# Memory input's buffer as the home of two expert chunks, whole-line down weights for all but two pairs, output from two queues

### What is the reference?

```python
h = rmsnorm(x, g_mix); proj = h @ w_in
merged = sum over b of sigmoid(gate_b) * (mixer_b(proj) @ w_branch[b])   # attention, pooling, SSD
x = x + merged @ w_mix_out
x = x + mem_cross_attention(rmsnorm(x, g_xattn), rmsnorm(mem, g_mem), w_xq, w_xkv, w_xo)
h = rmsnorm(x, g_moe)                      # router: one group of four, two experts in it, weights comb
for e in range(16):                        # w_exp_gate, w_exp_up: 1024 x 512, w_exp_down: 512 x 1024
    a = silu(h @ w_gate[e]) * (h @ w_up[e])
    y = y + comb[:, e:e + 1] * (a @ w_down[e])
return rmsnorm(x + y, g_final)
```

### Which lines change?

Three things. The memory input's buffer `hm` (two chunks' worth) becomes the home of two expert chunks, which are issued with the MIXED ones, right behind the trunk's two `mv` chunks; two homes in `ah1` and `al1` leave the ring in their place, where `rows_hi` (which stood in `hm`) now lies, and the squares' throw-away output moves from `hm` to `gain_b` and `toep`. The ring stays at 38 homes. `WHOLE` takes in pairs 0 and 1, so that only pairs 6 and 7 load their down weights in halves. And of the four output pieces ScalarE now scales one and VectorE three; SyncE stores two, and ScalarE's own queue the other two.

```diff
-MIXED = 4
+MIXED = 6
...
-WHOLE = range(2, PAIRS - 2)
+WHOLE = range(PAIRS - 2)
...
-        squares = [hm[:, j // 2, 512 * (j % 2):512 * (j % 2) + 512] for j in range(4)]
+        squares = [u[:, 512 * j:512 * j + 512] for u in (gain_b, toep[:, :, :].rearrange("p h n -> p (h n)")) for j in range(2)]
...
-        rows_hi, rows_lo = over_("hm", "rows_hi", [P, T, D], F32R), over_("big", "rows_lo", [P, T, D], F32R)
+        rows_hi, rows_lo = over_("ah1", "rows_hi", [P, T, D], F32R, skip=4 * CH), over_("big", "rows_lo", [P, T, D], F32R)
...
-        HOMES += [(u[:, 1, :], "m1") for u in (ah1_raw, al1_raw)]
+        HOMES += [(hm[:, t, :], "mem_cols") for t in range(T)]
+        HOMES += [(al1_raw[:, 1, :], "m1")]
         HOMES += [(raw[:, j, :], f"raw{j}") for j in range(RAW - 1)]
-        HOMES += [(ah1_raw[:, 0, :], "scores"), (al1_raw[:, 0, :], "scores"), (flat(qT), "scores")]
+        HOMES += [(ah1_raw[:, 0, :], "scores"), (flat(qT), "scores")]
...
             for t in range(T):
-                for half, ready in ((1, s_("final_rows")), (0, s_("final_rows_act"))):
-                    c = slice(512 * half, 512 * half + 512)
-                    sp.wait_ge(ready, t + 1)
-                    sp.dma_start(out[0, P * t:P * t + P, c], scaled[:, t, c]).then_inc(stored, 16)
+                sp.wait_ge(s_("final_rows"), t + 1)
+                sp.dma_start(out[0, P * t:P * t + P, 512:1024], scaled[:, t, 512:1024]).then_inc(stored, 16)
...
-            for t in range(T):
-                act.activation(scaled[:, t, 0:512], fin_rows[:, t, :], ACT.Copy, scale=rs[:, t:t + 1]).then_inc(s_("final_rows_act"), 1)
+            act.activation(scaled[:, 0, 0:512], fin_rows[:, 0, :], ACT.Copy, scale=rs[:, 0:1]).then_inc(s_("final_rows_act"), 1)
+            for t, ready, count_ in ((0, s_("final_rows_act"), 1), (1, s_("final_rows"), T + 1)):
+                act.wait_ge(ready, count_)
+                act.dma_start(out[0, P * t:P * t + P, 0:512], scaled[:, t, 0:512]).then_inc(stored, 16)
...
             for t in range(T):
                 dve.tensor_scalar(scaled[:, t, 512:1024], fin_half(t), rs[:, t:t + 1], None, ALU.mult).then_inc(s_("final_rows"), 1)
+            dve.tensor_scalar(scaled[:, 1, 0:512], fin_rows[:, 1, :], rs[:, 1:2], None, ALU.mult).then_inc(s_("final_rows"), 1)
```

More of the change, by code:

```diff
@@ L624, in half_squares @@
                     act.wait_ge(ready, base + T * half + t + 1)
-                    junk = squares[T * half + t]
-                    d_mean(x[:, t, 512 * half:512 * half + 512], ss4[:, T * half + t:T * half + t + 1], junk, s_("x_squares"))
+                    d_mean(x[:, t, 512 * half:512 * half + 512], ss4[:, T * half + t:T * half + t + 1], squares[T * half + t], s_("x_squares"))
             def hi_of(dst, src, done, scale=1.0):
```

### What does the profiler show before the change?

The page is one execution under the profiler, slowest core; times in us unless marked ns, Lnnn a source line. Parts: engine busy times, 40 slices in busy tenths (PEclk is TensorE's granted clock), DMA queues, the critical chain, the costliest instruction groups (busy, mean ns, idle before and its releaser), DMA issues.

```text
span 493.1 us, 7009 instructions
## 1 busy us (share of the span) xinstructions
PE 481.1 (98%) x2708; PEld 326.6 (66%) x2708; DVE 256.9 (52%) x496; ACT 192.8 (39%) x341; POOL 15.7 (3%) x30
## 2 busy tenths in 40 slices
PE   9999999999999999999999999999999999999992
PEld 8998998788888888888997534433443344433341
DVE  3784799888788689986675531112121111111113
ACT  4645566466626565455675212111111121111113
POOL 1000000000120000000100000000000000000000
PEclk9999999999999999999999999999999999999997
DMA  7887676453356648999799999999999999999992
GB/s 259 292 303 236 196 254 193 128 187 102 109 181 192 178 129 275 321 318 344 240 345 397 399 398 407 402 409 409 410 408 406 410 410 409 410 408 399 396 349 91
DMA packets 64202, 149.28 MB, mean 303 GB/s; under 512 B 8806, under 2 KB 15140, under 8 KB 64164
## 3 DMA queue, kind: packets, MB, share of 16 engines
q1 hardware_dynamic: 64148, 148.76, 83.3%
q10 hardware_dynamic: 16, 0.00, 0.0%
HBM read 147.69 MB, written 1.05 MB: 302 GB/s over the span
## 4 chain that ended last, share of the span: by engine, by line
PE 54%; issue 44%; DVE 0%; ACT 0%; POOL 0%; POOLq 0%; ACTq 0%
PE bank L1593 15%; PE bank L1594 15%; PE bank L1595 15%; PE bank L1616 1%; PE bank L1604 1%; PE bank L1720 1%; PE bank L1743 1%; PE bank L1716 1%; PE bank L1625 0%; PE bank L1912 0%; PE bank L1872 0%; PE bank L1841 0%; PE bank L1881 0%; PE bank L1848 0%; PE bank L1840 0%
## 5 line engine op out<-in xcount | busy, mean ns | idle before, releaser
L1010 DVE TENSOR_TENSOR wl<-raw,wh 128x1024 fp32r<-128x1024 f32 (+1 forms) x78 | 91.9, 1195 | 24.2 <-ACT wh L629 22.9
L629 ACT ACTIVATE wh<-raw 128x1024 fp32r<-128x1024 f32 (+2 forms) x81 | 81.7, 1025 | 57.4 <-PE bank L1595 43.2
L1593 PE MATMUL bank<-wh,ah 128*128 128x512 f32 (+2 forms) x248 | 95.1, 383 | 0.1
L1594 PE MATMUL bank<-wl,ah 128*128 128x512 f32 (+2 forms) x248 | 93.3, 376 | 0.0
L1595 PE MATMUL bank<-wh,al 128*128 128x512 f32 (+2 forms) x248 | 93.3, 376 | 0.0
L1593 PEld LDWEIGHTS bank<-wh,ah 128*128 128x128 f32 x248 | 46.7, 188 | 9.0 <-DVE wl L1010 0.5
L1595 PEld LDWEIGHTS bank<-wh,al 128*128 128x128 f32 x248 | 46.6, 188 | 8.6
L1594 PEld LDWEIGHTS bank<-wl,ah 128*128 128x128 f32 x248 | 46.7, 188 | 7.8
L1593 PE MATMUL bank<-ah,wh 128*128 128x256 f32 x160 | 45.7, 286 | 0.1
L1594 PE MATMUL bank<-al,wh 128*128 128x256 f32 x160 | 45.2, 283 | 0.0
L1595 PE MATMUL bank<-ah,wl 128*128 128x256 f32 x160 | 45.2, 283 | 0.0
(11 more groups left out here) (408 smaller groups left out, 897.3 us busy)
## 6 DMA issues: line engine op xcount, KB each, us to landing
raw<-in_w_in SPq DMA_DIRECT2D x47, 512.0 KB, 5.0
gates<-in_w_exp_down SPq DMA_DIRECT2D x13, 512.0 KB, 11.3
raw<-in_w_branch SPq DMA_DIRECT2D x12, 512.0 KB, 4.2
wh_raw<-in_w_exp_up SPq DMA_DIRECT2D x12, 512.0 KB, 13.3
raw<-in_w_exp_up SPq DMA_DIRECT2D x11, 512.0 KB, 15.0
wl_raw<-in_w_exp_gate SPq DMA_DIRECT2D x11, 512.0 KB, 12.5
gates<-in_w_exp_gate SPq DMA_DIRECT2D x9, 512.0 KB, 13.4
wl_raw<-in_w_exp_down SPq DMA_DIRECT2D x9, 512.0 KB, 13.9
```

Of the source, the lines that this page charges most:

```text
L629: act.activation(dst, src, ACT.Copy, scale=scale).then_inc(done, 1)
L1010: dve.tensor_tensor(wl[:, n % RING, 0:sz], raw[:, n % RING, 0:sz], wh[:, n % RING, 0:sz].bitcast(F32), ALU.subtract)\
L1593: pe.matmul(dst, st[0], mv[0], start=start, stop=False, skip_group_check=True)
L1594: pe.matmul(dst, st[0], mv[1], start=False, stop=False, skip_group_check=True)
```

### What were the times without the change?

| | before |
|---|---|
| time, median of 3 runs | 494.92 us |
| time of the profiled execution, its span | 494.85 us, 493.1 us |
| TensorE busy | 481.1 us (98%) |
| VectorE, ScalarE busy | 256.9 us (52%), 192.8 us (39%) |
| moved by DMA | 149.28 MB, mean 303 GB/s |
| DMA packets under 2 KB, under 8 KB, all | 15140, 64164, 64202 |

### Faster or slower?

The edit cost 1.7% of the run time.

| | before | after |
|---|---|---|
| time, median | 494.94 us (494.88 to 494.97, 4 runs) | 503.44 us (503.02 to 504.74, 4 runs) |
| ratio | | 1.0167, 95% interval 1.0151 to 1.0183 |
| profiled execution, its span | 494.85 us, 493.1 us | 504.74 us, 503.0 us |
| TensorE busy | 481.1 us (98%) | 482.4 us (96%) |
| moved by DMA | 149.28 MB, 303 GB/s | 149.28 MB, 297 GB/s |

The change makes the kernel 8.5 us slower. The same bytes are moved, in 2048 fewer packets, and TensorE's busy time hardly differs. The profiled execution is the slowest of the four and lies 1.3 us above the median, so its 9.9 us against the profile of before are a little more than the change costs.

A forecast was written before the change was run, and what follows sets the result against it. From about 250 to 480 us the kernel was taken as bound by the experts' weight loads, with the output a chain behind. Gains of 1.0, 1.0 and 1.2 us summed to 3.2 us, giving 491.7 us, range 490.3 to 493.3 us.

The forecast's parts named there:

- the second term: Down weights of pairs 0 and 1: 4 KB lines load 16 chunks in 20.6 in place of 21.9 us, gain 1.0 us.
- The early chunks: At 240 to 246 us: two chunks issued some 7 us earlier gain one chunk, partly lost again: 1.0 us.
- the strongest way to a loss: Cross-attention waits for `xo` loads behind the two chunks; homes free some 2.6 us later, about 496.5 us; slower 0.05.
- The output: At the end: four store issues, 2.90 us in a row, take about 1.45 on two queues; gain 1.2 us.

### Why was the prediction wrong?

The prediction added three gains, 1.0 us for two expert chunks loaded earlier, 1.0 us for the down weights of pairs 0 and 1 in whole rows (lines of 4 KB in place of 2 KB), 1.2 us for the output from two queues, and forecast 491.7 us. The kernel took 503.44 us, 8.5 us more than the 494.94 us before.

**The step that failed is the second term: it priced whole rows by the length of their lines alone, and put at nothing, without a reason, how long they hold their homes.** The homes are the 38 buffers that take the experts' chunks. The prediction counted them (at the later waits the ring has as many as before), and that is so; but whole rows hold theirs longer. In halves, a unit serves one half of the columns and its home is free when that half is done, at about 304.5 us for pair 0. In whole rows, all four units serve both halves of the columns, and between the two stand the gate and up products of the next expert, the gathers and a scatter; the first home is free at 317.5 us. SyncE refills the homes in one fixed order, so it stood for 19.0 us at that one, while eight homes of expert 3 behind it had come free by about 313 us. What was queued lasted until about 309 us; then the DMA engines lay idle. From 308 to 324 us they moved 48 and 246 GB/s where before it was 397 and 410: 4.1 MB missing, 10.1 us at 408 GB/s. That idle stretch is the main cause of the measured loss: the median run was 8.5 us longer, the profiled one, from which these rates are, 9.9 us.

**Three runs show it.** With the whole rows of pairs 0 and 1 taken back alone, the rest of the change kept, the time was 495.14 us, a ratio of 0.9998 to the kernel before. With the whole rows alone put into the kernel before, it was 504.44 us, a ratio of 1.0198. And with everything of the change kept but expert 3's units loaded ahead of pair 0's rows, so that homes already free come up first, the wait fell to 9.5 us and the time to 496.89 us, a ratio of 1.0031 in place of 1.0167. That kernel had the same lines and the same work on TensorE, so four fifths of the loss came from neither; a home held across the halves, at the head of a queue with one order, made it. With only pair 0 back in halves the time was 497.30 us: pair 1 alone holds the queue for 13.3 us, which leaves 1.4 MB unmoved, some 3 us.

The Trainium skill, page "DMA: Bandwidth & Descriptors", section "Anatomy of one DMA — SWDGE (gpsimd) path", which is written for loads issued by GpSimd, notes that DMA engines do not wait on semaphores: a wait happens on the issuing sequencer, ahead of the transfer. The trace agrees for these loads of SyncE: during SyncE's 19.0 us no other load of that queue was issued, free homes or not.

**Why the profile of before did not warn loudly enough.** Pairs 2 to 5 had whole rows already, and from 320 to 443 us the DMA engines moved 409 GB/s in the mean. SyncE waited for whole rows there too, once for 9.9 us (the last figure; total and number of such waits stand before it):

```profile
SPq L450 <- PE bank L2030: 16.8, 8, 9.9
```

But the loads issued just before that wait landed 14.1 to 15.5 us after their issue, so enough was queued and nothing stood still. The last five had been issued back to back, 0.94 to 1.19 us each, and SyncE came late to the held home. Ahead of pair 0's home in the kernel after, the last six issues took 0.33 to 0.43 us each, and SyncE waited in between for homes; it came early, and the wait was twice as long. The row to read was that wait, beside the time from issue to landing, not the DMA share.

**The early chunks: moved, then given back.** They went out at 228.85 and 231.29 us as forecast and delayed nothing of the trunk (the home that cross-attention's output frees was refilled at 258.57 us, before at 258.98), so the strongest way to a loss that the prediction named, homes freed late because cross-attention waits for its weights behind the two chunks, did not occur. With the whole rows alone taken back, 228 to 246 us ran at 314 GB/s against 290 before, 0.43 MB or 1.06 us ahead. From 246 to 292 us it then ran at 374 against 382, 0.37 MB less, since the next homes come free no sooner. Over both, 357 against 356 GB/s. The term of 1.0 us was right for the gap and wrong for the end: a part was expected to be lost later, nearly all of it was.

**The lines: at most the size forecast.** With whole rows alone put into the kernel before, 258 to 308 us ran at 406 GB/s against 398, 0.4 MB or 1.0 us, as forecast; but over 228 to 308 us it was 368 against 365, 0.6 us. In the changed kernel, 228 to 308 us ran at 367 GB/s, and at 365 with the whole rows taken back, 0.4 us. The hold cost some ten times the forecast gain.

**The output: nothing in place of 1.2 us.** With the output change alone the time was 495.25 us, a ratio of 1.0009 (0.9999 to 1.0019). The step that failed here took the end of the last issue for what sets the end. With that change alone the last issue ended 1.6 us sooner, and the wait for the stores to land grew from 2.5 to 4.8 us.

### What carries over to other kernels?

A change of the shape in which weights arrive is also a change of how long their buffers are held. Before making a load serve two uses that other work separates, take the time from the moment the queue will want the buffer to the second use, and compare it with the loads queued at that moment, by their time from issue to landing; what is longer is idle time. In a queue that refills in one order, one long-held buffer blocks every free one behind it, so load what is held long behind what is spent soon.

### What did the runs show of the hardware?

When loads stop, one DMA engine seems to be behind the others. The rates of the changed kernel from 296 to 326 us, in 40 slices of 0.75 us:

```profile
GB/s 399 410 415 410 404 421 404 404 415 415 410 399 421 415 382 399 311 120 33 27 22 0 0 0 0 0 0 0 0 11 251 355 371 388 355 355 388 382 410 404
```

After the fall from full rate, at about 309 us, 33, 27 and 22 GB/s go on for 2.3 us, near a sixteenth of 409 (25.6). The load issued last, at 298.07 us, landed 14.1 us later, at 312.2 us, some 3 us after the rate had fallen. A window in this tail has a DMA share of 0.06, one sixteenth (the last two figures are the share and GB/s):

```profile
311.00:311.70 0.70, 0.70 (x6) 0.16 (x4) 0.00 (x0) 0.00 (x0) 0.00 (x0) 1.00 0.06 23
```

The stores at the end show the same tail at 23 GB/s. That it is one engine is inferred from the rate and the share; no view here names it.
